# Routing of the first token group under the second group's projections, a later gelu, and a deeper ring of landing slots in the tail

## The edit

Key scores of the first group are copied to memory of their own, and the router of this group lives on into the second front. Its eight routing pieces are now steps of the background stream: four for the first tile ahead of all rows, and four for the second tile between the first tile's dots. The norm stage at the start of the second front has no background steps any more, and its first projection has a list of paces. The gelu stage moves from before the sparse attention to behind the cached attention of the samples. Paces are changed, and 46 rows of the stream are left when the tail begins (they are run between the pieces of its first routing). The tail has its own ring of 11 slots: the five old and six new, in memory that the weight ring now gives back at the end of the fronts. In compress stages a background step now comes at every second page in place of one per turn of the outer loop.

```diff
@@ stage_project
+                if aside:
+                    aside(act, i)
-                        G.bg(pace[kq])
+                        G.bg(pace[i][kq] if isinstance(pace, list) else pace[kq])
@@ stage_compress
-                G.bg(pace)
+                    G.bg(pace * (u % 2))
+class Ring:
+    def __init__(self, rows, landed, used, before=()):
+        self.rows, self.landed, self.used, self.before = rows, landed, used, before
@@ class Pick
+        slot, turn = number % len(ring.rows), number // len(ring.rows)
+        self.row = ring.rows[slot]
+        self.landed, self.used = (ring.landed[slot], 16 * (turn + 1)), (ring.used[slot], turn + 1)
+        self.free = (ring.used[slot], turn) if turn else ring.before[slot] if slot < len(ring.before) else None
+def gather_row(nc, pool, table, ids, pick):
+    if pick.free:
+        pool.wait_ge(*pick.free)
+    nc.gpsimd.indirect_dma_start(pick.row, None, table, bass.IndirectOffsetOnAxis(ids, 0)).then_inc(pick.landed[0], 16)
@@ stage_first_experts, now stage_first_scores
         def _(act):
             for t in range(2):
-                act.wait_ge(shifted, t + 1)
-                nc.scalar.activation(n.gate[:, t, :], n.gate[:, t, :], ACT.Exp).then_inc(exped, 1)
-        @block.vector
-        def _(dve):
-            dve.wait_ge(iota_loaded, 16)
-            for t in range(2):
-                dve.wait_ge(scored, t + 1)
-                for piece in range(4):
-                    router.route(dve, piece, t, P, ps[:, t, :, :], n.gate[:, t, :], n.eid[:, t, :])
+                act.wait_ge(scored, t + 1)
+                nc.scalar.copy(scores[:, t, :, :], ps[:, t, :, :])
@@ first_group_stream
+    dve.wait_ge(n.iota_loaded, 16)
+    for piece in range(4):
+        yield route(0, piece)
     for t in (0, 1):
-        for pick in n.u_picks[t]:
+        for pick in u_picks[0][t]:
+            if t == 0 and pick.k in (5, 10, 15, 20):
+                yield route(1, pick.k // 5 - 1)
             ...
+def first_group_exp(nc, n, act, t):
+    act.wait_ge(n.first_shifted, t + 1)
+    nc.scalar.activation(n.gate[:, t, :], n.gate[:, t, :], ACT.Exp).then_inc(n.first_exped, 1)
@@ stage_first_gelu
-            G.bg(2 * PICKS - G.done)
+            while G.done < 2 * PICKS:
+                G.bg(1)
@@ stage_last_experts
+        more = sb("more", [P, MORE, D])
+        ring = Ring([n.ring[:, s, :] for s in range(RING)] + [more[:, s, :] for s in range(MORE)], n.last_landed, n.last_used,
+                    before=[(n.used[s], -(-(4 * PICKS - s) // RING)) for s in range(RING)])
@@ front
-            stage_norm(nc, tag("na"), G, tiles, n, n.g["norm_attn"], hT, pace=pace["norm"])
+            stage_norm(nc, tag("na"), G, tiles, n, n.g["norm_attn"], hT)
-                pace=pace["project"], ahead=...)
+                pace=pace["first"], ahead=...,
+                aside=(lambda act, i: first_group_exp(nc, n, act, i // 4) if i in (1, 4) else None) if second else None)
-            if second:
-                stage_first_gelu(nc, n, G)
             ...
                 sample_nsa(nc, n, G, Zq, cks, cvs, svrows, grow, oT, pace["cached"])
+                stage_first_gelu(nc, n, G)
@@ trunk
-        pace = dict(norm=6, project=(2, 2, 2, 1), merge=(5, 2), small=1, retention=2, states=4, attend=2, compress=1, cached=(16, 13, 8, 5),
-                    memory=(22, 20))
+        pace = dict(norm=4, first=[(4, 0, 0, 0), (1, 1, 2, 1)] + 4 * [(2, 2, 1, 1)], project=(2, 2, 1, 1), merge=(5, 2), small=1, retention=2, states=2, attend=2,
+                    compress=1, cached=(13, 10, 7, 5), memory=(18, 16))
-            n.W = WeightRing(es.enter_context(sbuf(nc, "W", [P, SLOTS_W, 4, 4 * P], high=True)),
+            n.W = WeightRing(attention.enter_context(sbuf(nc, "W", [P, SLOTS_W, 4, 4 * P], high=True)),
```

More of the change, by code:

```diff
@@ L43 @@
 RING = 5
+MORE = 6
 SLOTS_W = 4
@@ L254, in bg @@
         for _ in range(steps if self.stream else 0):
-            if next(self.stream, "dotted") != "dotted":
-                self.done += 1
+            self.done += next(self.stream, None) == "row"
 class WeightRing:
@@ L415, in __init__, with stage_project @@
         self.kind, self.pairs, self.table, self.first_scale = kind, pairs, table, first_scale
-def stage_project(nc, tag, n, G, w, col0, nblk, src, home, cols=None, finish=None, pace=(0, 0, 0, 0), ahead=None):
+def stage_project(nc, tag, n, G, w, col0, nblk, src, home, cols=None, finish=None, pace=(0, 0, 0, 0), ahead=None,
+                  aside=None):
     C = cols or G.C
@@ L2004, in _ @@
             nc.vector.tensor_copy(sk[:, :, :], ps[:, :, :])
+class Ring:
+    def __init__(self, rows, landed, used, before=()):
+        self.rows, self.landed, self.used, self.before = rows, landed, used, before
 class Pick:
[L2010 to L2017, removed]
-    number = itertools.count()
[L2021 to L2033, removed]
@@ L2036, in gather_row @@
[L2036 to L2046, removed]
@@ L2049, in add_row, with __init__ @@
-def add_row(nc, n, dve, pick, weight, x):
-    dve.wait_ge(n.landed[pick.slot], pick.landed)
-    nc.vector.scalar_tensor_tensor(x, n.ring[:, pick.slot, :], weight, x, ALU.mult, ALU.add).then_inc(n.used[pick.slot], 1)
+    def __init__(self, ring, number, tile, k):
+        self.tile, self.k = tile, k
+        slot, turn = number % len(ring.rows), number // len(ring.rows)
+        self.row = ring.rows[slot]
+        self.landed, self.used = (ring.landed[slot], 16 * (turn + 1)), (ring.used[slot], turn + 1)
+        self.free = (ring.used[slot], turn) if turn else ring.before[slot] if slot < len(ring.before) else None
@@ new lines, in plan_picks @@
+def plan_picks(ring, tiles, samples):
+    number = itertools.count()
+    tables = []
+    for _table in range(2):
+        picks = {t: [Pick(ring, next(number), t, k) for k in range(PICKS)] for t in tiles}
+        tables.append((picks, [Pick(ring, next(number), None, b) for b in range(NS)] if samples else []))
+    return tables
+def gather_row(nc, pool, table, ids, pick):
+    if pick.free:
+        pool.wait_ge(*pick.free)
+    nc.gpsimd.indirect_dma_start(pick.row, None, table, bass.IndirectOffsetOnAxis(ids, 0)).then_inc(pick.landed[0], 16)
@@ L2052, in add_row, with dot_row @@
+def dot_row(nc, dve, pick, h, out):
+    dve.wait_ge(*pick.landed)
+    nc.vector.scalar_tensor_tensor(pick.row, pick.row, 1.0, h, ALU.mult, ALU.mult, accum_out=out).then_inc(pick.used[0], 1)
+def add_row(nc, dve, pick, weight, x):
+    dve.wait_ge(*pick.landed)
+    nc.vector.scalar_tensor_tensor(x, pick.row, weight, x, ALU.mult, ALU.add).then_inc(pick.used[0], 1)
     dve.drain()
@@ L2062, in __init__ @@
         self.nc, self.iota, self.exped, self.shifted, self.routed = nc, iota, exped, shifted, routed
-        self.s0, self.s1 = sb("s0", [P, G, PK]), sb("s1", [P, G, PK])
+        self.s1 = sb("s1", [P, G, PK])
         self.val, self.idx, self.idf = sb("val", [P, PH, 2, TOPK]), sb("idx", [P, PH, 2, TOPK], U32), sb("idf", [P, PH, 2, TOPK])
@@ L2079, in top16, with route @@
             dve.drain()
-    def route(self, dve, piece, number, rows, scores, g, out):
+    def route(self, dve, piece, number, rows, s0, g, out):
         nc, r = self.nc, slice(0, rows)
-        s0, s1, val, idx, idf, top, pos = self.s0, self.s1, self.val, self.idx, self.idf, self.top, self.pos
+        s1, val, idx, idf, top, pos = self.s1, self.val, self.idx, self.idf, self.top, self.pos
         part, parf, e01, ef, sm = self.part, self.parf, self.e01, self.ef, self.sm
@@ L2139, in key_scores, with stage_first_scores @@
     return last
-def stage_first_experts(nc, tag, n, qT, u, v, x1_dram, y_prompt):
+def stage_first_scores(nc, tag, n, qT, scores, u, v, x1_dram, y_prompt):
+    u_picks, v_picks = n.first_picks
     with ExitStack() as es:
-        sb = lambda name, shape, dt=F32: es.enter_context(sbuf(nc, f"{tag}_{name}", shape, dt))
         sem = lambda name: new_sem(nc, es, f"{tag}_{name}")
         ps = es.enter_context(nc.psum_tensor(tag + "_ps", [P, 2, 2 * PH, PK], F32))
-        iota_loaded, scored, shifted, exped = sem("iota_loaded"), sem("scored"), sem("shifted"), sem("exped")
-        router = Router(nc, sb, n.iota, exped, shifted, n.routed)
+        scored = sem("scored")
         block = es.enter_context(stage_block(nc))
@@ L2154, in _ @@
         def _(sp):
-            sp.dma_start(n.iota[:, :], n.c["peer"]).then_inc(iota_loaded, 16)
-            sp.wait_ge(iota_loaded, 16)
+            sp.dma_start(n.iota[:, :], n.c["peer"]).then_inc(n.iota_loaded, 16)
         @block.tensor
@@ L2180, in _ @@
                 pool.wait_ge(n.routed, t + 1)
[L2181 to L2182 removed]
+                for pick in u_picks[0][t]:
+                    gather_row(nc, pool, u, n.eid[:, t, pick.k:pick.k + 1], pick)
                     if t == 1 and pick.k == RING:
@@ L2185, in _ @@
             for t in (0, 1):
-                for pick in n.v_picks[t]:
-                    gather_row(nc, n, pool, v, n.eid[:, t, pick.k:pick.k + 1], pick)
```

(112 more changed lines are left out.)

4 lines of the change are left out of this document (removed).

## The program it belongs to

```python
q = (hb @ p['peer_wq']).reshape(tb, 8, 2, 64)
s = einsum('nhpk,hpek->nhpe', q, p['peer_subkeys'])     # 128 keys per half
v, ix = lax.top_k(s, 16)
cand = (v[:, :, 0, :, None] + v[:, :, 1, None, :]).reshape(tb, 8, -1)
cid = (ix[:, :, 0, :, None] * 128 + ix[:, :, 1, None, :]).reshape(tb, 8, -1)
sc, sel = lax.top_k(cand, 16)
eid = take_along_axis(cid, sel, axis=-1)                 # 128 experts per token
g = softmax(sc, axis=-1)
act = gelu(einsum('nd,nhkd->nhk', hb, p['peer_u'][eid]), approximate=False)
y = einsum('nhk,nhkd->nd', g * act, p['peer_v'][eid])
```

## Baseline

| | |
|---|---|
| median of 3 runs | 5747.46 us (5739.86 to 5751.81) |
| profiled execution | 5761.73 us, span 5759.9 us |
| TensorE matmul busy | 3588.7 us (62%) |
| VectorE busy | 2980.3 us (52%) |
| GpSimd busy | 1937.1 us (34%) |
| indirect gathers (software queue) | 1094.78 MB, 47.9% of 16 engines' span |
| mean granted TensorE clock | 0.761 |
| all transfers | 1524.36 MB, 265 GB/s |

### One profiled run, no edit

One profiled execution on the slowest core, in us unless ns is written; L12 is line 12 of the kernel. 1 busy time (PEld: TensorE's weight loads), 2 busy tenths in 40 slices (PEclk: granted clock), 3 DMA queues, 4 the chain that ended last, 5 costly groups with the idle time before them and its releaser, 6 DMA issues. The chain is left out here.

```text
span 5759.9 us, 39215 instructions
## 1 busy us (share of the span) xinstructions
PE 3588.7 (62%) x14876; PEld 2848.0 (49%) x14876; DVE 2980.3 (52%) x3780; ACT 368.1 (6%) x906; POOL 1937.1 (34%) x1048
## 2 busy tenths in 40 slices
PE   7889969898429568944155886998500000555556
PEld 6778858787427457833145775877400000222222
DVE  1120231100485665744885567563599998545553
ACT  1010110100000000100020001000000000000000
POOL 0000000000033444312544454361077777555554
PEclk9999969999769669965575896699755555577778
DMA  4434413344259789866767798897199888899998
GB/s 145 148 113 152 132 59 128 125 151 174 74 228 394 275 308 398 333 236 225 298 230 283 303 392 345 346 384 277 60 369 371 346 357 350 330 350 361 357 359 321
DMA packets 404413, 1524.36 MB, mean 265 GB/s; under 512 B 41394, under 2 KB 102162, under 8 KB 267546
## 3 DMA queue, kind: packets, MB, share of 16 engines
q0 software_dynamic: 150336, 1094.78, 47.9%
q1 hardware_dynamic: 215618, 410.26, 20.6%
q10 hardware_dynamic: 38272, 16.82, 1.1%
HBM read 1502.70 MB, written 23.23 MB: 265 GB/s over the span
## 5 line engine op out<-in xcount | busy, mean ns | idle before, releaser
L2039 POOL DMA_INDIRECT ring<-in_peer_u,eid x256 | 463.3, 1810 | 2346.5 <-DVE gate L2129 1576.9
L2039 POOL DMA_INDIRECT ring<-in_peer_v,eid x256 | 508.5, 1986 | 621.8 <-DVE hx L2051 566.6
L1896 PE MATMUL m_psg<-hT,W 128*128 128x256 f32 (+1 forms) x3072 | 687.6, 386 | 22.9 <-DVEq L157 22.9
L2039 POOL DMA_INDIRECT ring<-in_peer_u,ex_eid x256 | 547.2, 2138 | 427.3 <-DVE ex_gate L2129 235.5
L2051 DVE SCALAR_TENSOR_TENSOR hx<-ring,dots,hx 128x2048 f32<-128x2048 f32 x256 | 601.5, 2350 | 94.2 <-DMA ring<-in_peer_v,eid 79.8
L1896 PEld LDWEIGHTS m_psg<-hT,W 128*128 128x128 f32 x3072 | 590.0, 192 | 117.4 <-DVEq L157 25.1
L2297 PE MATMUL ex_ps<-ring,ex_wdiag 128*128 128x512 f32 x768 | 417.3, 709 | 338.6 <-DMA ring<-in_peer_v,ex_eid 338.6
L2046 DVE SCALAR_TENSOR_TENSOR ring<-ring,hx 128x2048 f32<-128x2048 f32 x256 | 578.5, 2287 | 92.7 <-DMA ring<-in_peer_u,eid 71.1
L2046 DVE SCALAR_TENSOR_TENSOR ring<-ring,h 128x2048 f32<-128x2048 f32 x256 | 583.4, 2291 | 50.4 <-DMA ring<-in_peer_u,ex_eid 49.5
L2051 DVE SCALAR_TENSOR_TENSOR ex_x<-ring,ex_dots,ex_x 128x2048 f32<-128x2048 f32 x160 | 376.5, 2353 | 346.9 <-DMA ring<-in_peer_v,ex_eid 340.0
L2039 POOL DMA_INDIRECT ring<-in_peer_v,ex_eid x256 | 393.5, 1537 | 375.9 <-PE ex_ps L2297 281.3
(11 more groups left out here) (480 smaller groups left out, 4400.7 us busy)
## 6 DMA issues: line engine op xcount, KB each, us to landing
W<-in_w_in SPq DMA_DIRECT2D x200, 1024.0 KB, 5.3
W<-in_w_branch SPq DMA_DIRECT2D x48, 1024.0 KB, 7.9
W<-in_w_out SPq DMA_DIRECT2D x32, 1024.0 KB, 5.1
W<-in_w_mem_kv SPq DMA_DIRECT2D x16, 1024.0 KB, 5.1
W<-in_peer_wq SPq DMA_DIRECT2D x16, 1024.0 KB, 5.0
ms_keys<-in_cache_mem_k SPq DMA_DIRECT2D x8, 1024.0 KB, 11.9
mv_vals<-in_cache_mem_v SPq DMA_DIRECT2D x8, 1024.0 KB, 15.8
na_x<-in_x_prompt SPq DMA_DIRECT2D x4, 1024.0 KB, 7.1
```

What stands on the lines that cost most here:

```text
L1896: last = nc.tensor.matmul(out[:, b, 0:C], n.W.slot(unit)[:, k, b * P:(b + 1) * P], rows[:, k0 + k, 0:C], start=(first and k == 0), stop=(f ...
L2039: nc.gpsimd.indirect_dma_start(n.ring[:, pick.slot, :], None, table, bass.IndirectOffsetOnAxis(ids, 0)).then_inc(n.landed[pick.slot], 16)
```

## On the chip

Faster: a run takes 4.6% less time than it did.

The changed kernel takes 5482.56 us (median of 4 runs, 5478.52 to 5492.68) against 5749.64 us for the kernel before: ratio 0.954, 95% interval 0.9521 to 0.9559. The forecast was 5557 us, in a range of 5490 to 5640, so direction and order of size were right, and the time lies 7 us under the range. The profiled execution has a span of 5490.9 us.

A forecast was written before the change was run, and what follows sets the result against it. Limits: TensorE in the second front, VectorE in its gaps and the tail's dot half, gathers in the add half. Front 137 - 10 + 55 + 45 - 30, about 200 us shorter; tail about 10 longer: 5557 us, range 5490 to 5640.

The forecast's parts named there:

- Routing under the first projection: Start of second front: first group's routing hidden and the norm without rows take about 120 us and another 15 to 20 off.
- The 10 us that I set against it: First projection of the second front: a cost of 10 us, as VectorE has about 200 us of work for TensorE's 200.
- The gelu burst: Second front, 2750 to 2800 us: with gelu after cached attention, VectorE's burst of some 24 rows goes, 55 us gained.
- Smaller paces: State, cached and memory stages: about 30 rows leave stages where VectorE matters, 45 us gained.
- Late rows: Late residual and norm stages of the second front: rows that now still run there cost 30 us.
- 46 rows in the tail: Tail: 46 rows at 2.35 us each add 108 us.
- The slots: Tail: eleven slots return most of the rows' cost, 25 us in the dot half and about 70 in the add half.
- a full queue and a deeper start: Add half of the tail, held by gathers: these two together give about 70 us.
- VectorE's gaps: Dot half of the tail: VectorE, busy 235 of 250 us, can only lose its gaps, 25 us gained.
- The opposite outcome: Rival, whole kernel: slots give nothing, tail costs 108 us, front gives only 90, for 5765 us; slower had chance 0.03.
- Its third part: Part of the rival for 5765 us: late rows stretch the residual and norm stages; no size of its own.

The follow-up runs named there:

- run 33: Not a run or kernel: the words only say that retention, cached and memory stages together run 33 rows less.

## Afterwards

### Why the prediction was right in direction and mechanism and too small

**Outcome and main cause.** The kernel went from 5749.64 to 5482.56 us, 267 us. The biggest single cause is the ring of eleven slots: with five slots in the tail and all else changed, the kernel took 5648.38 us, so the slots give 166 us. The second is the hidden routing: put back into a stage of its own it made the kernel 5594.06 us, so hiding it gives 111.5 us. What stays, 267 - 166 - 111.5, is a loss of about 11 us for all that moved background rows: fewer of them in the early norm, the gelu burst, the retention, cached and memory stages (a gain), and more in the last stages and the tail (a cost that eats it all). This rest is a difference and was not measured by a run of its own.

**Routing under the first projection: right, and nearly its size.** I put 120 us for the routing stage and 15 to 20 us for rows in the norm stage behind it. The traces have 111 and 43 us: I had priced the norm from one stretch of 20 us of a stage that is 65 us long. The 10 us that I set against it, for a projection whose VectorE is nearly full, did not come: the projection takes 190 us with 170 us and with 66 us of VectorE work in it, and took 198 us before the change.

**The gelu burst: 55 us forecast, 83 us in the trace.** I took the burst to be some 24 rows inside a 50 us stretch; by the paces it was 33 dots, and by the trace 2739 to 2822 us. But as a gain of its own it is mostly a transfer: with the gelu back at its old place the changed kernel took 5515.34 us, only 33 us more, because 46 rows then left the tail (113 us) and 13 rows the last residual and norm stages (32 us).

**Smaller paces, 45 us forecast:** retention, cached and memory stages together run 33 rows less (I took 30) and are about 65 us shorter, and 16 us of it are back in the compress stages, where 16 rows more are run. **Late rows, 30 us forecast:** 56 us in residual and norm (24 rows, 32 to 88 us) and 15 us in the output projection. The late rows thus cost some 42 us more than I took, and the compress and merge stages about 27 us that I had not put in at all; that nearly cancels what the norm (26 us), the projection (18), the burst (28) and the smaller paces (20) gave beyond the forecast. So the front came out at -209 us against a forecast of about -200, and that it came so near is in good part luck.

**46 rows in the tail: right.** 108 us were forecast; the first stretch of the tail grew from 72 to 185 us, 113 us.

**The slots: the term that failed.** The mechanism was right, its size was not. I gave the slots 25 us in the dot half and 70 us in the add half, 95 us in all. They are worth 166 us: the dot half went from 737 to 689 us (48 us), the add half from 737 to 617 us (120 us). With the measured 166 us in place of 95 us, the forecast would have been 5557 - 71 = 5486 us.

In the add half the error was in the rate. Before the change, with nothing but rows in flight, the transfers reached 418 GB/s in one stretch, and the add half ran at about 357 GB/s with a DMA share of 0.94. I had both rates before me and still gave a full queue and a deeper start together only 70 us, less than a tenth of the half; the prediction has no working for it. In fact 737 us x 357 / 418 is 629 us, 108 us less by the rate alone, and that is what eight slots show (625 us at 418 GB/s). The other 12 us of eleven slots are rows that had moved before the half began: length times rate is 263 MB before and 258 MB after, which is an estimated five rows of 1 MB. A share of busy time is no measure of how near the rate is to its ceiling: the same 1 MB rows moved at 357 GB/s at 0.94 and at 418 GB/s at 1.01, 17% more rate for 7% more share.

In the dot half I meant to take VectorE's gaps, and took too few of them: the stretch that I read has 15 us of gaps in 250 us, which makes 44 us in 737, and I put 25. VectorE was busy 682.79 of 737 us before and 670.60 of 689 us after, so the gaps fell from 54 to 18 us. The other 12 us are no cheaper work: one dot has 2291 ns before and 2285 to 2286 ns after, which is 585 to 586 us for 256 of them, yet they cover 583 us of time before and 573 us after: the records of dots that follow each other without a gap overlap. VectorE is now the limit of this half, and further slots win nothing (690 us with eight, 689 us with eleven).

The opposite outcome that I had named, 5765 us, needed slots that give nothing and routing that blocks the first projection; neither came (166 us, and a projection of 190 us). Its third part came: the late rows did stretch the residual and norm stages.

**Why five slots were short.** In the add half 256 rows took 735 us with five slots, 2.87 us a row, so a slot came round every 5 x 2.87 = 14.4 us; 8.2 us of it is the median time to landing, and the rest is waiting for, and use by, VectorE or TensorE. GpSimd issues the gathers, and its waits in that half say who had the slots, first for the kernel with five slots:

```profile
POOL ring L2042 <- PE ex_ps L2309: 270.5, 93, 5.8
POOL ring L2042 <- issue: 49.6, 152, 3.6
POOL ring L2042 <- DVE ex_x L2052: 18.2, 8, 3.9
```

and then with eleven (us in total, times, longest us):

```profile
POOL ex_more L2042 <- PE ex_ps L2310: 100.2, 46, 4.7
POOL ring L2042 <- PE ex_ps L2310: 69.1, 35, 2.9
...
```

With eleven GpSimd still waits for TensorE, 169 us, but transfers are already queued and the DMA engines don't run dry (share 1.01).

A row's gather in the add half is 1505 to 1566 ns on GpSimd in the mean, and 8 to 20 us to landing. With this the trace agrees with the Trainium skill, "Perfetto Trace Analysis", section "DMA Instruction — SWDGE (GPSIMD)", by which the profile's end of such an instruction is the end of writing descriptors and not of the movement.

Spreading TensorE's rows among VectorE's with five slots took only 28 us off (5619.91 us), so what matters is mainly the number of slots, and less that three rows wait for TensorE in a row. GpSimd waited for TensorE as long in that order (274.7 us), so how much of the shortage is TensorE's slow release of slots stays open: no run took TensorE's share away. Numbers between five and eight slots were not tried. An estimate from the figures here: at the 2.44 us a row of the half with eight slots (625 us for 256), a turn that stayed at 14.4 us would need six.

The Trainium skill, "DMA: Bandwidth & Descriptors", section "Where 436 GB/s comes from", says that for transfers from HBM the HBM side, about 358 GB/s, binds. By it the 357 GB/s of the kernel before would have been the ceiling and the slots worth nothing in the add half. The trace of this kernel, which runs on one core, differs, and it decides: 418 GB/s over 617 us. The table in the same page's section "Measured (HBM→SBUF, 128 partitions, SWDGE, issued from GpSimd)" gives 425 GB/s for 16 MB on a single core; the 418 GB/s here, in gathers of 1 MB with several in flight, come near that.

### What to carry to other kernels

Price a deeper ring by the best rate that the same transfers reach anywhere in the same trace, not by what is missing to a DMA share of 1.0; here that would have given 629 us, and the kernel with eight slots has 625 us. Stop adding slots when the time to landing grows and the rate doesn't. And keep a ledger of background work by stage: a row moved out of a bare stretch is a gain only if it lands under another engine's work. The routing pieces did (111.5 us), while the rows of the gelu burst mostly moved from one bare stretch to another: of a burst that would have been 183 us, the later gelu saved 33.

### What the runs showed of the hardware

- Gathers of 1 MB in rows of 8 KB go at 418 GB/s over 617 us (up to 422 GB/s in slices of the page after) with eleven landing slots, while VectorE and TensorE use the landed rows beside them (378 and 392 us busy of 617 us).
- With more slots the time to landing grows: 8.2, about 12.6 and 19.2 to 19.8 us with five, eight and eleven slots, while the rate goes from 359 to 418 and stays at 418 GB/s.
- VectorE's work in the first projection went from 66 to 170 us of 190 without slowing TensorE beside it (180 and 179 us busy, granted clock 0.97 in both).
- The granted TensorE clock in the add half rose from 0.73 to 0.81 with eleven slots, and TensorE's busy time fell only from 405 to 392 us. With five slots and TensorE's rows spread the clock was 0.82, and the matmuls were longer in the mean (742 against 709 ns). So the mean clock of a stretch with idle time in it doesn't tell how long a matmul takes.
